# Attention of one trunk layer: which work stands beside which attention

### What does this kernel compute?

```python
x (1536 rows per core) ; mod = silu(cond) @ w_mod + b_mod -> shift_a, scale_a, gate_a, shift_f, scale_f, gate_f

def _layer(x, mod, p, ctx_ckv=None, ctx_kr=None, rope=None):
    h = _rms(x, p['g_attn_pre']) * (1.0 + scale_a) + shift_a
    proj = h @ p['w_in']                      # 1024 x 1440: q_lora 256, kv_lora 128, k_rope 32, u 512, v 512
    u, v = jax.nn.gelu(proj[..., i2:i3]), jax.nn.gelu(proj[..., i3:])
    q = (_rms(cq, p['g_q']) @ p['w_uq']).reshape(B, T, MLA_HEADS, QK_NOPE + QK_ROPE)
    ckv = _rms(ckv, p['g_kv'])
    k, val = _expand_kv(ckv, kr, p['w_ukv'])  # latent tokens: rotary on q and kr, 256 cached context keys ahead
    attn = _attend(q, k, val)                 # 8 heads; 1280 keys for latent tokens, 256 for context tokens
    sgu = _sgu(u, v, p['w_sgu'], p['b_sgu'], p['g_sgu'], p['beta_sgu'])
    mix = jnp.concatenate([attn, sgu], axis=-1) @ p['w_o']
    x = x + gate_a * _rms(mix, p['g_attn_post'])
    h = _rms(x, p['g_ffn_pre']) * (1.0 + scale_f) + shift_f
    f = jnp.square(jax.nn.relu(h @ p['w_ff1'])) @ p['w_ff2']
    x = x + gate_f * _rms(f, p['g_ffn_post'])
    return x, ckv, kr
```

### Which lines change?

The latent attention is woven with modulation products 4 to 9 only (and the preparation of the mixer's weights, the load of w_o, and twelve steps of PAD, which emit nothing and only shift the weave). The Gelu projections U and V of each block stand in stretches of their own (gates). Each context attention is woven with the output projection of the block before, cut into quarters. Projections of the next block follow the gates, the mixer SG follows those. PSUM's banks are dealt out by phase, scores run two steps ahead in the latent attention, and five of eight softmax reciprocals of a context block are done as Ln and Exp on ScalarE. Each modulation product has a buffer name of its own laid over other tiles, tiles are laid out anew, and the loads of weights are moved; feed-forward rows of a later group are normalised and transposed four steps later in the group.

```diff
-COST = dict(T=1.0, LOW=6.5, CT=4.0, U=8.0, V=8.0, SG=3.0, QN=2.0, QR=4.0, QP=2.0, VV=1.0, K=1.0, S=1.0, PV=1.0, O=16.0,
-            MG=8.0, F1=4.0, F2=4.0, FT=0.5)
-
-
-def front(i):
-
-    out = [("XS", i), ("XN", i)]
-    out += [("T", i, kc) for kc in range(8)]
-    out += [("LOW", i, t) for t in range(4)]
-    out += [("U", i, cu) for cu in range(4)]
-    out += [("CT", i)]
-    out += [("V", i, t) for t in range(4)]
-    out += [("VST", i)]
-    out += [("SG", i, k) for k in range(4)]
+COST = dict(T=1.0, LOW=6.5, CT=4.0, U=8.0, V=8.0, SG=3.0, QN=2.0, QR=4.0, QP=2.0, VV=1.0, K=1.0, S=1.0, PV=1.0, OQ=4.0,
+            MQ=2.5, F1=4.0, F2=4.0, FT=0.5, PAD=1.0)
+
+
+def mods(js):
+
+    out = []
+    for j in js:
+        out += [("MQ", j, q) for q in range(4)] + [("MG", j)]
     return out
...
 def heads_latent():
-    out = [("S", 1, 0)]
+    out = [("S", 1, 0), ("S", 1, 1)]
     for n in range(80):
         h, kt = divmod(n, 10)
-        if n + 1 < 80:
-            out.append(("S", 1, n + 1))
+        if n + 2 < 80:
+            out.append(("S", 1, n + 2))
...
+def projections(i):
+
+    out = [("T", i, kc) for kc in range(8)]
+    out += [("LOW", i, t) for t in range(4)]
+    return out + [("CT", i)]
+
+
 def keys_context(i):
     out = [("KR2", i)]
     for p in range(4):
         out += [("QP", i, 2 * p), ("QP", i, 2 * p + 1), ("K", i, p, 0), ("VV", i, p)]
+    return out
+
+
+def gates(i):
+    return [("U", i, cu) for cu in range(4)] + [("V", i, t) for t in range(4)] + [("VST", i)]
+
+
+def residual(i):
+    out = []
+    for t in range(4):
+        out += [("OQ", i, t, q) for q in range(4)] + [("O", i, t)]
+    return out
...
-                if fc == 10:
+                if fc == 14:
                     out.append(("FP", g + 1))
-                if 14 <= fc < 22:
-                    out.append(("FT", g + 1, fc - 14))
+                if 18 <= fc < 26:
+                    out.append(("FT", g + 1, fc - 18))
...
 def make_order():
-    out = [("XS", 0), ("XN", 0), ("XS", 1)]
-    out += [("T", 0, kc) for kc in range(8)] + [("XN", 1)]
-    out += [("LOW", 0, t) for t in range(4)] + [("KR", 0)]
+    out = [("PHASE", "free"), ("XS", 0), ("XN", 0)]
+    out += [("T", 0, kc) for kc in range(8)]
+    out += [("LOW", 0, t) for t in range(4)] + [("KR", 0), ("XS", 1), ("XN", 1)]
     out += [("T", 1, kc) for kc in range(8)] + [("CT", 0), ("CTX",)]
-    out += [("LOW", 1, t) for t in range(4)] + [("KR", 1), ("WP",)]
-    out += [("U", 1, cu) for cu in range(4)] + [("CT", 1), ("WP2",)]
-    out += [("V", 1, t) for t in range(4)] + [("VST", 1)]
+    out += [("LOW", 1, t) for t in range(4)] + [("KR", 1), ("CT", 1)]
     out += [("QN", 1, p) for p in range(4)] + [("QR", 1, g) for g in range(2)]
     out += [("K", 1, 0, c) for c in range(3)] + [("KR2", 1)] + [("K", 1, 1, c) for c in range(3)]
     out += [("VV", 1, kt) for kt in range(10)]
-    out += [("SG", 1, k) for k in range(4)]
-    b = front(2)
-    side = [("MG", j) for j in range(4, 12)] + [("GA",)]
-    b = b[:10] + side[0:2] + [side[8]] + b[10:14] + side[2:4] + b[14:19] + side[4:6] + b[19:] + side[6:8] + [("GF",), ("LWO",)]
-    out += weave(heads_latent(), b)
-    out += [("XS", 3), ("XN", 3)]
-    out += weave(keys_context(2), [("O", 1, t) for t in range(4)])
-    f3 = front(3)[2:]
-    out += weave(heads_context(2), f3 + [("LW", 0)])
-    out += weave(keys_context(3), [("O", 2, t) for t in range(2)]) + [("LW", q) for q in (1, 2, 3)]
-    out += weave(heads_context(3), [("O", 2, t) for t in (2, 3)])
-    out += [("FP", 0)] + [("FT", 0, kc) for kc in range(8)] + [("LW", q) for q in (4, 5, 6)]
-    for t in range(4):
-        out += [("O", 3, t), ("F1", 0, t)]
-    out += [("LW", 7)]
+    out += [("PHASE", "latent")]
+    out += weave(heads_latent(), [("PAD",)] * 12 + mods(range(4, 9)) + [("WP",)] + mods((9,)) + [("WP2",), ("LWO",), ("GA",), ("XS", 2), ("XN", 2), ("PAD",)])
+    out += [("PHASE", "free")]
+    out += gates(1) + projections(2) + [("SG", 1, k) for k in range(4)] + [("VL",)] + keys_context(2)
+    out += [("PHASE", "context")]
+    out += weave(heads_context(2), residual(1) + mods((10, 11)) + [("GF",)]) + [("XS", 3), ("XN", 3)]
+    out += [("PHASE", "free")]
+    out += gates(2) + projections(3) + [("SG", 2, k) for k in range(4)] + keys_context(3)
+    out += [("PHASE", "context")]
+    out += weave(heads_context(3), residual(2)) + [("LW", q) for q in (0, 1, 2)]
+    out += [("PHASE", "free")]
+    out += gates(3) + [("PHASE", "feed"), ("FP", 0)] + [("FT", 0, kc) for kc in range(8)]
+    out += [("F1", 0, n) for n in range(4)]
+    out += [("SG", 3, k) for k in range(4)] + [("LW", q) for q in (3, 4, 5)]
+    out += residual(3) + [("LW", 6), ("LW", 7)]
     return out + feed_forward(4)
...
+    wm = [over(a, "wm%d" % j, [128, 8, 512], BF16, a + 8192)
+          for j, a in enumerate((wo_at, wo_at + 8192, mix_at, mix_at + 8192) + (gv_at, gm_at) * 3 + (gv_at, vn_at))]
+    xnb = [over(a, "xnb%d" % i, [128, 4, D], BF16, a + 8192) for i, a in enumerate((gv_at, gv_at, mix_at, mix_at + 8192))]
...
-            return s[2] % 2 == 0 if s[1] < 2 else s[2] % 4 == 0
+            return s[2] % 2 == 0
...
-        rings = {"S": [[0, 1], 0], "ACC": [[2, 3], 0], "P": [[4, 5, 6, 7], 0], "O": [[4, 6], 0], "F1": [[0, 1], 0], "FT": [[2, 3], 0]}
+
+        phases = {
+            "free": {"P": [[0, 1, 2, 3, 4, 5, 6, 7], 0]},
+            "latent": {"S": [[0, 1, 4, 5], 0], "ACC": [[2, 3], 0], "P": [[6], 0], "K": [[7], 0]},
+            "context": {"S": [[0, 1], 0], "ACC": [[2, 3, 4], 0], "P": [[5], 0], "O": [[6], 0]},
+            "feed": {"P": [[4, 5, 6, 7], 0], "O": [[4, 6], 0], "F1": [[0, 1], 0], "FT": [[2, 3], 0]},
+        }
+        rings = phases["free"]
...
-            elif kind == "O":
-                if k == 0:
+            elif kind == "OQ":
+                if k == 0 and step[3] == 0:
                     pe.wait_ge(*at("att", i, 7))
                     pe.wait_ge(*at("sgu", i, 3))
                     pe.wait_ge(*at("w", "o"))
-                b = take("O", step, ("gm", i, k), n=2)
-                for kc in range(8):
+                if step[3] == 0:
+                    take("O", ("O", i, k), ("gm", i, k), n=2)
+                b = bank_of["O", i, k]
+                for kc in (2 * step[3], 2 * step[3] + 1):
                     for half in range(2):
                         ins = pe.matmul(psf(b + half), mixT[i % 2][:, kc, k * 128:(k + 1) * 128], w_o_bf[:, kc, half * 512:(half + 1) * 512], start=kc == 0, stop=kc == 7)
-                ins.then_inc(*on(s_full[b], *step))
-            elif kind == "MG":
+                if step[3] == 3:
+                    ins.then_inc(*on(s_full[b], "O", i, k))
...
+    def norm_by_act(i, h):
+
+        return i > 1 and h % 3 != 0
...
+            elif kind == "NORM" and norm_by_act(i, k):
+                b = bank_of["ACC", i, k]
+                po = 64 * (k % 2)
+                rc = rec[k % 2][po:po + 64, :]
+                act.wait_ge(*at("att", i if k >= 2 else i - 1, k - 2 if k >= 2 else k + 6))
+                act.wait_ge(*at("ACC", i, k))
+                act.activation(out=rc, in_=psf(b)[64 - po:128 - po, :], func=AF.Ln).then_inc(*on(s_rec_a, "lnd", i, k))
+                act.wait_ge(*at("lnd", i, k))
+                act.activation(out=rc, in_=rc, func=AF.Exp, scale=-1.0).then_inc(*on(s_rec_a, "rec", i, k))
...
-                if k == 0 and i == 3:
-                    dve.wait_ge(*at("O", 1, 3))
-                if k >= 2:
-                    dve.wait_ge(*at("att", i, k - 2))
-                dve.wait_ge(*at("ACC", i, k))
-                dve.reciprocal(out=rc[po:po + 64, :], in_=psf(b)[64 - po:128 - po, :]).then_inc(*on(s_rec, "rec", i, k))
+                if not norm_by_act(i, k):
+                    if k >= 2:
+                        dve.wait_ge(*at("att", i, k - 2))
+                    dve.wait_ge(*at("ACC", i, k))
+                    dve.reciprocal(out=rc[po:po + 64, :], in_=psf(b)[64 - po:128 - po, :]).then_inc(*on(s_rec, "rec", i, k))
...
+        load_mod(5)
+        load_in("u", 416, 928, w_u)
+        pool.wait_ge(*at("MG", 0))
...
+        pool.wait_ge(*at("T", 1, 7))
+        load_mod(4)
+        load_in("v", 928, 1440, w_v)
...
-                if i + 2 < 12:
+                if i < 8:
                     pool.wait_ge(*at("MG", i))
                     load_mod(i + 2)
             elif kind == "LWO":
-                pool.wait_ge(*at("MG", 10))
-                pool.wait_ge(*at("MG", 11))
+                pool.wait_ge(*at("sgl"))
+                pool.wait_ge(*at("sgr_ps"))
                 pool.dma_start(out=w_o_bf[:], in_=w_o.rearrange("(kc p) n -> p kc n", p=128)).then_inc(*on16(d_w["o"], "w", "o"))
...
+            elif kind == "VL":
+
+                pool.wait_ge(*at("SG", 1, 3))
+                pool.wait_ge(*at("sgu", 1, 3))
+                load_mod(10)
+                load_mod(11)
             elif kind == "LW":
                 if i == 0:
```

(181 more changed lines are left out.)

31 lines of the change are left out of this document (10 added, 21 removed).

### Where does the old version spend its time?

The page is one execution under the profiler, slowest core; times in us unless marked ns, Lnnn a source line. Parts: engine busy times, 40 slices in busy tenths (PEclk is TensorE's granted clock), DMA queues, the critical chain, the costliest instruction groups (busy, mean ns, idle before and its releaser), DMA issues.

```text
span 928.7 us, 12425 instructions; the slowest of 8 cores (919.3 to 928.7 us)
## 1 busy us (share of the span) xinstructions
PE 644.6 (69%) x3897; PEld 366.7 (39%) x3897; DVE 353.7 (38%) x546; ACT 355.4 (38%) x760; POOL 88.8 (10%) x94
## 2 busy tenths in 40 slices
PE   0025935776756266763554594989989999899895
PEld 0024412222311022431222253656656666566563
DVE  3024385353214412674457441242232242422423
ACT  1404635556662312694243332324234233242222
POOL 8010020000002012103141240000000000000000
PEclk9975967977865767986686597999999999999998
DMA  9999202860600742203369999311020020100101
GB/s 181 161 197 196 44 1 91 148 95 0 92 0 1 122 147 79 75 1 49 86 108 197 164 195 209 82 48 45 1 91 1 1 91 2 46 1 1 46 2 46
DMA packets 45914, 72.96 MB, mean 79 GB/s; under 512 B 6838, under 2 KB 31872, under 8 KB 45852
## 3 DMA queue, kind: packets, MB, share of 16 engines
q0 software_dynamic: 33120, 35.41, 27.0%
q1 hardware_dynamic: 12732, 36.76, 11.7%
HBM read 94.31 MB, written 13.25 MB: 116 GB/s over the span
## 4 chain that ended last, share of the span: by engine, by line
PE 57%; DMA 14%; ACT 10%; DVE 9%; issue 7%; POOL 1%; another core or an unknown queue 1%; ACTq 0%; DVEq 0%; SPq 0%; POOLq 0%
PE ps_all L717 17%; PE ps_all L705 17%; PE ps_all L680 5%; DMA wm<-w_mod 5%; DMA x1d<-xr 3%; DVE rec L1137 3%; ACT junk L743 3%; DMA w_o_bf<-w_o 2%; PE ps_all L568 2%; PE ps_all L561 2%; PE ps_all L657 2%; DMA xr<-x1d 2%; PE ps_all L518 2%; ACT PT L838 2%; PE ps_all L632 2%
## 5 line engine op out<-in xcount | busy, mean ns | idle before, releaser
L705 PE MATMUL ps_all<-h2T,w 128*128 128x256 bf16 x1536 | 204.8, 278 | 12.4 <-ACT rl L866 12.4
L717 PE MATMUL ps_all<-w,hid 128*128 128x512 bf16 x768 | 201.6, 387 | 14.9 <-DVE ft L1180 14.5
L705 PEld LDWEIGHTS ps_all<-h2T,w 128*128 128x128 bf16 x1536 | 153.0, 100 | 74.7 <-issue 16.6
L1171 DVE TENSOR_TENSOR hid<-rl 128x256 bf16<-128x256 f32 x192 | 83.1, 436 | 227.4 <-ACT rl L866 220.6
L866 ACT ACTIVATE rl<-ps_all 128x256 f32<-128x256 f32 x192 | 73.7, 385 | 235.9 <-PE ps_all L705 232.4
L717 PEld LDWEIGHTS ps_all<-w,hid 128*128 128x128 bf16 x768 | 74.3, 99 | 68.6 <-issue 19.8
L1137 DVE RECIPROCAL rec<-ps_all 64x512 f32<-64x512 f32 x24 | 80.5, 3355 | 51.7 <-PE ps_all L657 47.3
L838 ACT ACTIVATE PT<-ps_all 128x512 bf16<-128x512 f32 x112 | 64.3, 597 | 69.1 <-PE ps_all L632 43.7
L680 PE MATMUL ps_all<-w_o_bf,mixT 128*128 128x512 bf16 x192 | 57.1, 464 | 29.2 <-DMA w_o_bf<-w_o 20.6
L657 PE MATMUL ps_all<-PT,Vt 128*128 128x512 bf16 x80 | 38.3, 479 | 37.4 <-ACT PT L838 37.4
L743 ACT ACTIVATE junk<-ps_all 128x128 bf16<-128x128 f32 (+2 forms) x40 | 21.4, 534 | 96.1 <-PE ps_all L680 72.8
(11 more groups left out here) (191 smaller groups left out, 701.6 us busy)
## 6 DMA issues: line engine op xcount, KB each, us to landing
w<-w_ff POOLq DMA_DIRECT2D x16, 1024.0 KB, 32.6
wm<-w_mod POOLq DMA_DIRECT2D x12, 1024.0 KB, 14.0
xr<-xp SPq DMA_DIRECT2D x16, 512.0 KB, 9.0
xr<-xs SPq DMA_DIRECT2D x12, 512.0 KB, 13.9
x1d<-xr SPq DMA_DIRECT2D x12, 512.0 KB, 5.4
xr<-x1d SPq DMA_DIRECT2D x12, 512.0 KB, 5.6
yp<-xr SPq DMA_DIRECT2D x8, 512.0 KB, 2.7
w_o_bf<-w_o POOLq DMA_DIRECT2D x1, 2048.0 KB, 23.1
```

Source lines behind the costliest of these rows:

```text
L705: ins = pe.matmul(psf(b)[:, 0:256], w1[k // 4][:, kc, (k % 4) * 128:(k % 4 + 1) * 128], h2T[i % 2][:, kc, :], start=kc == 0, stop=kc == 7)
L717: ins = pe.matmul(psf(b), hid[(i * N_FC + k) % N_HID][:, x * 128:(x + 1) * 128], w2[k // 4][:, k % 4, half * 512:(half + 1) * 512], start= ...
L1171: dve.tensor_tensor(out=hid[n % N_HID][:, :], in0=rl[n % 2][:, :], in1=rl[n % 2][:, :], op=ALU.mult).then_inc(*on(s_hid, "hid", i, k))
```

### What were the times without the change?

| | us |
|---|---|
| median of 3 runs | 939.48 (935.58 to 950.47) |
| profiled execution | 929.9, span of the slowest core 928.7 |
| spans of the cores | 919.3 to 928.7, granted clock 0.837 to 0.857 |
| TensorE busy | 644.6 (69%) |
| ScalarE busy | 355.4 (38%) |
| VectorE busy | 353.7 (38%) |
| GpSimd busy | 88.8 (10%) |

### What was predicted before the run?

Up to the feed-forward no engine was taken as full; TensorE, the longest chain, waits for badly ordered work. Savings of 85 us and 20 given back: 939 - 85 + 20 = 874, stated as 872 us, range 835 to 918 (8 in 10).

### Did it help?

Run time went down by 6.7%.

| | before, us | after, us |
|---|---|---|
| median | 937.53 (931.86 to 950.47, 4 runs) | 872.00 (869.06 to 875.99, 4 runs) |
| profiled execution | 929.9, span 928.7 | 869.8, span 868.6 |
| TensorE busy | 644.6 | 632.9 |
| ScalarE busy | 355.4 | 333.7 |
| VectorE busy | 353.7 | 320.1 |

The ratio of after to before is 0.9329, 95% interval 0.9298 to 0.9360: about 63 us less. The forecast was 872 us, range 835 to 918.

The account below looks back on a forecast made before the run.

Parts of the forecast that it names:

- the function tables: ScalarE between 160 and 480 us: about 6 table loads instead of 32, 33 us less, 30 of it on the path.
- the load of w_o: TensorE's 20.6 us wait for w_o: loading it under the latent attention saves 20 us.
- The reciprocals: Context attention, 19.5 us wait for normalised heads: five of eight reciprocals on ScalarE, with a third accumulator bank, save 12 us.
- The mixer's term: TensorE's 19.3 us wait for vn: placing the mixer after the next block's projections saves 15 us.
- The first feed-forward rows: TensorE's 9.0 us wait at the feed-forward's first rows: covering it with the last block's Gelu work saves 8 us.
- The 20 us given back: Latent attention without gap-filling projections, and lone stretches: TensorE may wait for exponentials, the clock already low; 20 us lost.
- slow case: Lone stretches at the lower clock and feed-forward weights too late: about 90 us more, near 960 us; slower had chance 0.05.

### Why was the prediction right?

The forecast was 872 us and 872.00 was measured. The mechanism was right for the terms that carry most of the gain, the function tables and the load of w_o. That the sum came out so close is luck: two terms were too large (15 us that brought 7, 8 us that brought nothing), two too small (30 us against 39, 20 against 25), and what was given back came from other waits than the forecast named.

**The main cause is the function tables.** In the kernel before, ScalarE evaluated Gelu between exponentials of the attention and loaded its function table 32 times at 1.283 us between 160 and 480 us; now 6 times. With Relu in place of Gelu in both kernels, which needs no second table, the old order took 43 us less (ratio 0.954) and the new one only 4 us less (plus or minus 7); their distance shrank from 63 us to 24 (plus or minus 7). So 39 us (plus or minus 8) of the 63 is the loads. The forecast gave them 30, of 33 us of busy time. Counted over the whole kernel 28 loads are gone, 36 us; so they are worth about their own time, within the noise. Part of it is not waiting but clock: in the old order without the loads TensorE's busy time fell from 644.6 to 626.5 us.

**The wait for w_o counted in full.** The forecast gave 20 us for the output projection no longer waiting for its weights. With that load alone put back right before its first use, the wait was 24.3 us and the kernel took 898.1 us, 25 us more.

**The reciprocals were sized rightly, but act elsewhere.** The forecast gave 12 us for ten reciprocals of 3.36 us moved from VectorE to Ln and Exp on ScalarE, together with a third accumulator bank, against the wait of 19.5 us for normalised heads in the context attention. With the reciprocals put back alone the kernel took 885.0 us, 11 us more; but that wait stayed away, and instead TensorE waited 9.8 us longer for VectorE's other work at and behind the output projections. So the wait for the heads was removed by something else in the new order, the third bank or the output projection placed between the heads; which one was not tried.

**The mixer's term was twice too large.** The forecast gave 15 us for placing the mixer after the next block's projections, since TensorE waited 19.3 us for vn. Put back, it cost 7 us (plus or minus 5). The projections need hT, which VectorE makes only after its work on gv; so TensorE now waits 16.7 us for hT in the same places, and with the mixer put back it waited 21.3 us for vn and 2.2 for hT. The step that failed was to fill a wait with work whose own input comes from the engine that causes it.

**The first feed-forward rows saved nothing.** The forecast gave 8 us for covering the wait of 9.0 us for xn with Gelu work of the last block. In the kernel after the wait is 11.4 us. The chain of waits shows why: ScalarE ends the last Gelu at 434.3 us, then does its statistics with another table load of 1.28 us, VectorE scales gv from 437.5 us, and only at 441.3 us reaches the rows. This was read from the trace and not tried by itself.

**The 20 us given back had the right size and mostly the wrong reason.** The forecast expected TensorE to wait for exponentials in the latent attention once the projections were gone. It waits 0.2 us for them there. It waits 14.1 us for the copies of the later heads' keys, which VectorE makes behind a reciprocal of 3.36 us, and 12.4 us at the end of the latent attention for its last heads, which VectorE normalises behind the rows of the next block; in the output projections and behind them 29.3 us for VectorE to free banks, where the kernel before waited 19.3 us for the same work; and at the start of the feed-forward for weights. That last one is also what the forecast's slow case named, and it came true in part: the feed-forward after the last output projection takes 393.4 us where it took 384.0. With three of eight weight loads left out the kernel took 847.3 us, 28 us less. The slow case's other half, lone stretches at the lower level of the clock, came only at their starts: behind the waits of 12.4 and 4.1 us the 32 products of U took 9.4 and 10.0 us, the 32 of V right behind them, of the same size, 6.9. Over the whole kernel the mean granted clock of the profiled core rose, from 0.837 to 0.859.

In sum, the four terms measured by putting back or levelling one thing are 39 + 25 + 11 + 7 = 82 us, against 30 + 20 + 12 + 15 = 77 in the forecast. The whole is 63, so some 19 us (plus or minus 11) were given back, of which 9.4 are in the feed-forward. The parts were measured one at a time and need not add up exactly. The scores run two steps ahead, the banks dealt out by phase and the output projection in quarters were not tried apart.

### What carries over to other kernels?

Before weaving two streams to fill gaps, look at whether both need ScalarE with functions of different tables: each foreign function between two of the others costs a load ahead of it and one behind it, and here taking them out of the attention was worth 39 of 63 us. A wait for a weight at the head of an in-order engine's list cost its whole length here (24.3 us waited, 25 us lost), so it is a sure term of a sum. Before filling a wait with other work, look whether that work's input comes from the engine that causes the wait: 15 us hoped for, 7 gained. When the front of a kernel gets shorter, check the loads that are tied to its end: the weights of the next stage do not start earlier by themselves, and the two stalls of 6.9 and 9.7 us here each cost their length plus a restart at the lower clock (the next eight products took 1.87 us where they take 1.04).

### What was not expected of the hardware?

- A table load of 1.283 us cost 1.3 us of the kernel's time (33 loads, 43 us); nothing further per switch was seen.
- Ln and Exp on ScalarE over 64x512 took 0.59 and 0.63 us by the groups of the kernel after, where the reciprocal on VectorE took 3.36 us for the same tile, and no table load was added between them and the attention's Exp.
- After gaps of 6.9 and 9.7 us TensorE's first products took 1.87 and 1.91 us where the same instructions took 1.03 and 1.04, and came back to the upper level of the clock within 3 to 6 us.
